# A decoder layer in float32: the up-projection in three one-pass products of split operands

### Which function is being tuned?

```python
h = rms_norm(x, attn_norm_w)
q, k, v, bg, cg, u = split(h @ w_in)                 # 1024 -> 2304
attn = sliding_window_attention(rms(q), rms(k), v, sinks)
conv = bg * causal_dwconv3(cg * u, conv_mix_w)
x = x + concat(rms_norm(attn), rms_norm(conv)) @ w_out
h = rms_norm(x, ffn_norm_w)
up = causal_dwconv3(h @ w_up, ffn_conv_w)            # w_up 1024 x 5632
g, uu = split(up)
x = x + (silu(g) * uu) @ w_down                      # w_down 2816 x 1024
```

### Which lines change?

The up weights are split as the down weights were, each 128x1024 block into a rounded part (ScalarE) and a rest. Of the rests of up blocks Pool makes seven of eight from the seventh up tile on, VectorE the others and those of the down weights. Seven buffers of each kind hold the parts, five of them in space of tiles that are used up by then. The activations are split too. The first six up tiles take the activations without the row norm, as before; for the others Pool multiplies the activations by the norm, and ScalarE and VectorE split them again, so that VectorE convolves right out of PSUM with no multiplication by the norm. ScalarE makes the first tap of the gate half. A slot is free when the rests of its two blocks are made. The chunks are loaded in the order in which the blocks are used. The residual is transposed in passes 4 and 8 instead of at the end.

```diff
+RAW_TILES = 6
+PARTS = 7
 def chunk_order():
     order = [("tiles", t) for t in range(0, TILE_UP, 2)]
-    for i in range(NF // 2):
-        order += [("tiles", TILE_UP + 4 * i), ("tiles", TILE_UP + 4 * i + 2), ("down", 2 * i)]
-    return order
+    order += [("tiles", TILE_UP), ("tiles", TILE_UP + 2)]
+    for i in range(NF // 2 - 1):
+        order += [("tiles", TILE_UP + 4 * i + 4), ("down", 2 * i), ("tiles", TILE_UP + 4 * i + 6)]
+    return order + [("down", NF - 2)]
+def rest_engine(b):
+    kind, i = BLOCKS[b]
+    if b < 7:
+        return "pool" if b in (0, 2) else "dve"
+    return "dve" if kind == "down" or i % 8 == 7 else "pool"
+def subtract_rest(engine, b, done):
+    src, _, _ = raw_block(b)
+    engine.wait_ge(part_hi_out, b + 1)
+    engine.tensor_tensor(part_lo[b % PARTS][:, :], src, part_hi[b % PARTS][:, :].bitcast(F32),
+                         ALU.subtract).then_inc(done, 1)
...
 # SyncE, before a slot is refilled
-                    if kind == "tiles":
+                    if kind == "tiles" and first < TILE_UP:
                         sp.wait_ge(tile_done, first + 2)
                     else:
-                        sp.wait_ge(wd_hi_out, first + 2)
-                        sp.wait_ge(wd_lo_out, first + 2)
+                        for i in range(2):
+                            b = BLOCK_OF[...]
+                            sp.wait_ge(*rest_done(b))
...
 # Pool, after the squares of x1
+            subtract_rest(pool, 2, rest_by_pool)
+            pool.wait_ge(xg_lo_out, KT)
+            pool.wait_ge(x1_rms, 1)
+            for i in range(2):
+                half = slice(i * KT // 2, (i + 1) * KT // 2)
+                pool.tensor_tensor(x1g[:, half, :], x1g[:, half, :],
+                                   r_f[:, :].unsqueeze(1).broadcast_to((P, KT // 2, FW)), ALU.mult).then_inc(h_out, 1)
+            for b in range(7, len(BLOCKS)):
+                if rest_engine(b) == "pool":
+                    subtract_rest(pool, b, rest_by_pool)
...
 # ScalarE
+            def round_block(b):
+                src, came, value = raw_block(b)
+                act.wait_ge(came, value)
+                if b == SHARED_FROM:
+                    act.wait_ge(tile_done, N_IN)
+                if b >= PARTS:
+                    act.wait_ge(*block_used(b - PARTS))
+                act.activation(part_hi[b % PARTS][:, :], src, ACT.Copy).then_inc(part_hi_out, 1)
...
+                first_tap(f)
+                if f >= 1:
+                    round_gated(f - 1)
+                if len(ahead) == 3:
+                    for b in ahead[:2]:
+                        if b > 4:
+                            round_block(b)
+                act.wait_ge(ff_chain, chain_count(2 * f))
...
                 act.activation(silu_g[:, f % 2, :], acc_g[:, f % 2, :], ACT.Silu).then_inc(silu_out, 1)
+                round_block(ahead[-1])
...
 # TensorE
             def up(n):
-                product(UP[n % len(UP)][:, 0:FW], ("tiles", TILE_UP + n - n % 2), n % 2, lambda k: x1g[:, k, :],
-                        before=gained).then_inc(tile_done, 1)
+                pe.wait_ge(part_hi_out, b + 1)
+                for k in range(KT):
+                    if n == 0:
+                        pe.wait_ge(xg_lo_out, k + 1)
+                    w = hi[:, k * P:(k + 1) * P]
+                    pe.matmul(out, w, a_hi[:, k, :], start=k == 0, stop=False)
+                    pe.matmul(out, w, a_lo[:, k, :], start=False, stop=False)
+                pe.wait_ge(*rest_done(b))
+                for k in range(KT):
+                    mm = pe.matmul(out, lo[:, k * P:(k + 1) * P], a_hi[:, k, :], start=False, stop=k == KT - 1)
+                mm.then_inc(tile_done, 1)
...
 # VectorE, from the seventh up tile on out of PSUM
+                src = UP[n % len(UP)]
...
-                dve.tensor_scalar(acc, zt[:, 2:2 + OWN], taps[2], None, ALU.mult).then_inc(ff_chain, 1)
+                if part == 0:
+                    dve.wait_ge(tap_out, f + 1)
+                else:
+                    dve.tensor_scalar(acc, src[:, LOOK:FW], taps[2], None, ALU.mult).then_inc(ff_chain, 1)
```

More of the change, by code:

```diff
@@ L81, with split_blocks, rests_by @@
 RING = LAG + 2
+RAW_TILES = 6
+PART = KT * P
+PARTS = 7
+SHARED_FROM = 2
 def chunk_order():
     order = [("tiles", t) for t in range(0, TILE_UP, 2)]
-    for i in range(NF // 2):
-        order += [("tiles", TILE_UP + 4 * i), ("tiles", TILE_UP + 4 * i + 2), ("down", 2 * i)]
-    return order
+    order += [("tiles", TILE_UP), ("tiles", TILE_UP + 2)]
+    for i in range(NF // 2 - 1):
+        order += [("tiles", TILE_UP + 4 * i + 4), ("down", 2 * i), ("tiles", TILE_UP + 4 * i + 6)]
+    return order + [("down", NF - 2)]
 ORDER = chunk_order()
 CHUNK_OF = {key: n for n, key in enumerate(ORDER)}
+def split_blocks():
+    blocks = []
+    for f in range(NF):
+        blocks += [("up", 2 * f), ("up", 2 * f + 1)]
+        if f >= LAG:
+            blocks.append(("down", f - LAG))
+    return blocks + [("down", f) for f in range(NF - LAG, NF)]
+BLOCKS = split_blocks()
+BLOCK_OF = {key: b for b, key in enumerate(BLOCKS)}
+def rest_engine(b):
[3 more added lines that the diff above has]
+    return "dve" if kind == "down" or i % 8 == 7 else "pool"
+def rests_by(engine, b):
+    return sum(rest_engine(c) == engine for c in range(b + 1))
 def build(nc):
@@ L111, in build @@
         ring = [sbuf(f"ring{i}", [P, CHUNK]) for i in range(SLOTS)]
+        part_hi = [sbuf(f"part_hi{i}", [P, PART], F32R) for i in range(SHARED_FROM)]
+        part_lo = [sbuf(f"part_lo{i}", [P, PART], F32R) for i in range(SHARED_FROM)]
         coef = sbuf("coef_sb", [P, NCOEF])
@@ L118, in build @@
         xT = sbuf("xT", [P, KT, KW])
-        xg = sbuf("xg", [P, KT, KW])
-        xsq = sbuf("xsq", [P, KT, KW])
         x_sum = sbuf("x_sum", [P, KW])
@@ L124, in build @@
         r_xx = sbuf("r_xx", [P, KW])
[L125 to L136, removed]
         qn_h = sbuf("qn_h", [P, LOOK * GROUP])
         prob = sbuf("prob", [P, NQ, 2 * P])
-        probT = sbuf("probT", [P, 4, GROUP * P])
         mx = sbuf("mx", [P, NQ])
@@ L185, in build, with early_sbuf @@
         act_lo = sbuf("act_lo", [P, RING, OWN], F32R)
-        wd_hi = sbuf("wd_hi", [P, RING, D], F32R)
-        wd_lo = sbuf("wd_lo", [P, RING, D], F32R)
+        xg_hi = sbuf("xg_hi", [P, KT, FW], F32R)
+        xg_lo = sbuf("xg_lo", [P, KT, FW], F32R)
+        h_hi = sbuf("h_hi", [P, KT, FW], F32R)
+        h_lo = sbuf("h_lo", [P, KT, FW], F32R)
+        with ExitStack() as early:
+            def early_sbuf(name, shape):
+                return early.enter_context(nc.sbuf_tensor(name, shape, F32))
+            xg = early_sbuf("xg", [P, KT, KW])
+            xsq = early_sbuf("xsq", [P, KT, KW])
+            k_raw = early_sbuf("k_raw", [P, KW])
+            k_sq = early_sbuf("k_sq", [P, KW])
+            vT = early_sbuf("vT", [P, KW])
+            v_tok = early_sbuf("v_tok", [P, 3, P])
+            q_raw = early_sbuf("q_raw", [P, GROUP, FW])
+            q_sq = early_sbuf("q_sq", [P, GROUP, FW])
+            ln_k = early_sbuf("ln_k", [P, KW])
+            r_k = early_sbuf("r_k", [P, KW])
+            ln_q = early_sbuf("ln_q", [P, GROUP, FW])
+            r_q = early_sbuf("r_q", [P, GROUP, FW])
+            kn = early_sbuf("kn", [P, KW])
+            qn = early_sbuf("qn", [P, GROUP, FW])
+            probT = early_sbuf("probT", [P, 4, GROUP * P])
+        for i in range(SHARED_FROM, PARTS):
+            part_hi.append(sbuf(f"part_hi{i}", [P, PART], F32R))
+            part_lo.append(sbuf(f"part_lo{i}", [P, PART], F32R))
         out_sb = prob[:, :, :].rearrange("p h s -> p (h s)")[:, 0:D]
@@ L202, in build @@
         DOWN = bank[6:8]
-        TURNED_UP = 4
-        TURNED = [UP[(2 * NF - 1 - TURNED_UP) % len(UP)], SUM_F]
+        TURNED = SUM_F
+        TURN_AT = (4, 8)
         slot_in = [sem(f"slot_in{i}") for i in range(SLOTS)]
@@ L258, in build @@
         x1_gained = sem("x1_gained")
+        xg_hi_out = sem("xg_hi_out")
+        xg_lo_out = sem("xg_lo_out")
+        h_out = sem("h_out")
+        h_hi_out = sem("h_hi_out")
+        h_lo_out = sem("h_lo_out")
+        tap_out = sem("tap_out")
+        part_hi_out = sem("part_hi_out")
+        rest_by_pool = sem("rest_by_pool")
+        rest_by_dve = sem("rest_by_dve")
         x1_squared = sem("x1_squared")
@@ L269, in build @@
         act_lo_out = sem("act_lo_out")
-        wd_hi_out = sem("wd_hi_out")
-        wd_lo_out = sem("wd_lo_out")
         down_done = sem("down_done")
@@ L287, in conv_tile, with raw_block, rest_done, block_used @@
             return TILE_C + 3 * j + part
+        def raw_block(b):
+            kind, i = BLOCKS[b]
+            key = ("tiles", TILE_UP + i - i % 2) if kind == "up" else ("down", i - i % 2)
+            src, came, value = loaded(key)
+            return src[:, (i % 2) * PART:(i % 2 + 1) * PART], came, value
+        def rest_done(b):
+            engine = rest_engine(b)
```

(160 more changed lines are left out.)

### What did one profiled run look like?

One profiled execution on the slowest core, in us unless ns is written; L12 is line 12 of the kernel. 1 busy time (PEld: TensorE's weight loads), 2 busy tenths in 40 slices (PEclk: granted clock), 3 DMA queues, 4 the chain that ended last, 5 costly groups with the idle time before them and its releaser, 6 DMA issues.

```text
span 186.9 us, 3521 instructions; the slowest of 8 cores (185.1 to 186.9 us)
## 1 busy us (share of the span) xinstructions
PE 179.4 (96%) x1363; PEld 167.7 (90%) x1363; DVE 121.8 (65%) x358; ACT 61.2 (33%) x140; POOL 9.0 (5%) x28
## 2 busy tenths in 40 slices
PE   7489999999999999999999999999999999999993
PEld 7268999799889999999999999999999999999981
DVE  0262210899416231499999999888888888888853
ACT  2221215086340142833333344222333333233130
POOL 1000000000020075000000000000000000000000
PEclk9999999999999999999999999999999999999999
DMA  5999999999977729999999999999999999500003
GB/s 100 180 407 347 331 337 349 344 344 331 351 252 231 226 77 330 294 335 331 342 340 342 347 324 356 338 344 337 309 321 333 289 326 300 221 0 0 4 0 112
DMA packets 8223, 50.38 MB, mean 270 GB/s; under 512 B 912, under 2 KB 1296, under 8 KB 2448
## 3 DMA queue, kind: packets, MB, share of 16 engines
q1 hardware_dynamic: 7632, 49.29, 79.0%
q10 hardware_dynamic: 576, 0.88, 1.9%
HBM read 49.64 MB, written 0.52 MB: 268 GB/s over the span
## 4 chain that ended last, share of the span: by engine, by line
PE 92%; DMA 5%; SPq 1%; DVE 0%; DVEq 0%; issue 0%
PE bank L499 70%; PE bank L677 16%; DMA ring<-weights 5%; PE bank L535 1%; PE bank L581 1%; PE bank L524 1%; PE bank L570 0%; PE bank L690 0%; SPq L296 0%; PE bank L548 0%; PE bank L588 0%; PE bank L626 0%; PE bank L565 0%; SPq L298 0%; DVE prob L901 0%; PE bank L610 0%
## 5 line engine op out<-in xcount | busy, mean ns | idle before, releaser
L499 PEld LDWEIGHTS bank<-x1g,ring 128*128 128x128 f32 x704 | 81.9, 190 | 1.6
L499 PE MATMUL bank<-x1g,ring 128*128 128x130 f32 x704 | 82.2, 275 | 0.0
L499 PE MATMUL bank<-xg,ring 128*128 128x132 f32 (+2 forms) x288 | 42.1, 305 | 3.2 <-DMA ring<-weights 3.2
L499 PEld LDWEIGHTS bank<-xg,ring 128*128 128x128 f32 x288 | 37.8, 199 | 7.1 <-DMA ring<-weights 4.3
L882 DVE TENSOR_TENSOR wd_lo<-ring,wd_hi 128x1024 fp32r<-128x1024 f32 x22 | 26.8, 1220 | 3.5 <-ACT wd_hi L465 3.5
L465 ACT ACTIVATE wd_hi<-ring 128x1024 fp32r<-128x1024 f32 x22 | 22.8, 1041 | 0.0
L677 PE MATMUL bank<-wd_hi,act_hi 128*128 128x512 f32 x44 | 19.1, 434 | 0.0
L478 ACT ACTIVATE act_hi<-gated 128x128 fp32r<-128x128 f32 x22 | 6.8, 311 | 36.9 <-DVE gated L891 36.9
L677 PE MATMUL bank<-wd_hi,act_lo 128*128 128x512 f32 x44 | 17.4, 395 | 0.0
L476 ACT ACTIVATE silu_g<-acc_g 128x128 f32<-128x128 f32 x22 | 6.8, 310 | 32.1 <-DVE acc_g L875 32.1
L677 PE MATMUL bank<-wd_lo,act_hi 128*128 128x512 f32 x44 | 17.2, 390 | 0.0
(11 more groups left out here) (116 smaller groups left out, 116.6 us busy)
## 6 DMA issues: line engine op xcount, KB each, us to landing
ring<-weights SPq DMA_DIRECT2D x45, 1024.0 KB, 10.7
xT<-x_cols SPq DMA_DIRECT2D x2, 257.0 KB, 7.1
xT<-x_cols ACTq DMA_DIRECT2D x2, 257.0 KB, 8.8
ring<-weights SPq DMA_DIRECT2D x2, 256.0 KB, 8.0
ring<-weights SPq DMA_DIRECT2D x1, 512.0 KB, 10.5
const_sb<-const SPq DMA_DIRECT2D x1, 256.5 KB, 10.0
out_rows<-prob ACTq DMA_DIRECT2D x1, 256.0 KB, 2.6
out_rows<-prob SPq DMA_DIRECT2D x2, 128.0 KB, 1.9
```

The costliest lines, as they stand in the source:

```text
L499: mm = pe.matmul(out, w[:, (t * KT + k) * P:(t * KT + k + 1) * P], rhs(k), start=k == 0, stop=k == KT - 1)
```

### What were the times without the change?

| | before |
|---|---|
| time, median of 3 runs | 189.9 us (188.97 to 190.08) |
| profiled execution, span of the slowest core | 186.9 us |
| TensorE busy | 179.4 us (96%) |
| VectorE busy | 121.8 us (65%) |
| ScalarE busy | 61.2 us (33%) |
| Pool busy | 9.0 us (5%) |
| DMA | 50.38 MB, mean 270 GB/s |
| chain that ended last | 70% float32 products (L499), 16% down products (L677), 5% first weights |

### What was expected?

The prediction took TensorE, busy without a gap from 73 us, to set the time: 189.9 - 12.5 (faster passes) + 4 (given back) = about 181 us. It forecast 180.5 us, between 169 and 195 with 8 chances in 10.

### What happened to the run time?

The kernel now needs 37.7% more time.

The changed kernel takes 261.3 us (median of 4 runs, 259.4 to 270.6) against 189.6 us: a ratio of 1.377, 95% interval 1.371 to 1.383. The profiled execution spans 260.1 us on its slowest core. I had forecast 180.5 us.

A forecast was written before the change was run, and what follows sets the result against it.

The forecast's parts named there:

- The price of a product: TensorE's feed-forward loop: at 63 ns a one-pass product, a pass takes 4.4 instead of 4.97 us, 12.5 us less.
- What ScalarE, VectorE and Pool can bear: Feed-forward loop: ScalarE needs about 4.1 us a pass, VectorE about 4.0, Pool 4.2, against TensorE's 4.4.
- 2 us for all passes together: Feed-forward loop: four engines near one pace will not mesh perfectly, so 2 us are given back.
- Pool beside VectorE: Pool's subtraction of 1024 columns takes 2.4 us; the feared case, beside a busy VectorE, is over 3 us.
- 2 us for the normed activations: Where Pool, ScalarE and VectorE make the normed activations one after another: 2 us more given back.
- The way to the other side: Loop: Pool's subtraction over 3 us, or unhidden weight loads at 80 ns a product; a pass 5.3 us, kernel 199 us.

The follow-up runs named there:

- the reordering: The changed kernel with VectorE's rests of a pass put behind that pass's second convolution and gating instead of ahead of them: 253.8 us, ratio 1.336.

### Why was the prediction wrong?

The change made the kernel slower, 261.3 against 189.6 us, mainly because a one-pass product is paced by the load of its 128 weight columns and not by its stream. It costs 111 ns; with half of the weight columns it cost 62 ns, with about half of the streamed columns still 111. An up tile went from 16 loads, two for each full-precision product, to 24, from 1.87 to 2.68 us, and TensorE's pass from 4.97 to 6.74 us: 22 x 1.77 = 39 of the 72 us. In the loop TensorE was busy without a gap. Most of the rest is the clock, which fell to half after a stall at the start, and the helpers' lag at the end. The helpers would have been a limit about as near: with full-precision products and a mended order the kernel still took 228.7 us.

- **The price of a product: this step failed.** The prediction took 63 ns from a group of eight records with 64 weight columns, 29 ns apart by a rounded 0.4 us, and doubled it to 58. Those were other products (plain float32, 64 columns wide, 4 streamed), and none of the rows that it read showed a load of 128 columns with a shorter stream beside it. Why those loads came so much closer than half of 111 ns was not tried. A record of a full-precision product hid its load: its 117 ns are as long as two streams of 130 columns (2 x 58 ns by the prediction's own figure), and the load is no longer than that (worked out, not tried by itself).
- **What ScalarE, VectorE and Pool can bear: this step failed as well.** The prediction added up each engine's work (4.1, 4.0 and 4.2 us a pass), gave back 2 us for all passes together, and left out that they wait for one another in a ring: gating, the rounding of the product and of three weight blocks, the last one's rest, the second convolution, the next gating. It takes 7.3 us a pass. With full-precision products of the rounded parts put back, and the rests still made, the kernel took 251.5 us and TensorE waited. With VectorE's rests put behind the gating, and one-pass products, it took 253.8 us and TensorE's pass was the limit; with both, 228.7. As the two limits lie close to each other, taking either away shows little.
- **Pool beside VectorE: seen as a risk, but in the wrong place.** The prediction feared a subtraction of over 3 us on Pool; it took 2.42 us at the median, as estimated, and 2.74 on average. What was missed is the other direction: while it runs, VectorE's small operations on two SBUF operands stand still, and 0.29 us becomes 1.3 to 2.2. With Pool's subtractions cut to 8 columns, on top of full-precision products and the rests behind the gating, the kernel took 195.0 instead of 228.7 us, and these operations 0.29 us. The Trainium skill's GPSIMD Engine Reference, section 1. Specifications, says that Pool's SBUF interfaces are shared with VectorE, with contention for VectorE's instructions in a two-port mode or with two SBUF inputs; the trace agrees as to two inputs, and shows the size.
- **The same hold cost the clock at the start.** The split of the last activations (128x130) took 2.50 us beside Pool's rest of the third up block, TensorE stood still for 2 us, and the granted clock went from 1.00 to 0.50 (of 2.4 GHz, so 1.2) for over 40 us on the slowest core. With that rest moved to VectorE, on top of the reordering, 253.3 became 241.1 us. The prediction gave back 2 us for the normed activations, which are made later, and nothing for this split or the clock. The products have a part in it: with full-precision products and the rests behind the gating, the clock was 0.89 from 80 to 90 us after the same stall, and 0.50 with one-pass products (slowest cores).
- **The way to the other side** that the prediction named, weight loads that are not hidden, at 80 ns a product and 199 us, was the right mechanism with too small a number: at 111 ns, 48 products and 1.38 us of down products are 6.7 us a pass; 22 x 1.77 us alone gives 229.

The sum: TensorE was busy for 241.3 us, 62 more than before (179.4). 39 us are the products' pace. About 21 us are the clock, an estimate from the trace: it stood at 0.50 from 80 to 122 us, and at that clock a product took about 0.21 us instead of 0.11. TensorE's idle time rose from 7.5 to 18.8 us, with 2.2 us from 76 to 80 and 9.5 us behind 240, where the helpers finished late. The runs bear this out: putting VectorE's rests behind the gating took away 7.3 us (260.5 to 253.3), and removing the hold at the start 12.2 more (253.3 to 241.1). That is less than the clock's 21 us, as on the slowest cores the clock fell again later, to 0.80 over 10 us and 0.68 over 20 on the profiled one, 8 us by the same estimate. What one-pass products would give with one load for both halves of the activations, a stream of 260 columns, wasn't tried, nor one-pass products with Pool's subtractions cut.

### What carries over to other kernels?

Before splitting a matrix product into one-pass pieces, count the weight loads: with 128 weight columns and 130 streamed ones each piece paid 111 ns for its load, so three pieces lost to one full-precision product with two. Work that is dealt out to helpers is to be summed along the ring in which they wait for each other, not by engine. And Pool is no free engine beside VectorE: its elementwise work is to lie where VectorE has nothing short and urgent that works from SBUF alone.

### What did the runs show of the hardware?

- In float32r a load of 128 weight columns is hidden behind a stream only if that is as long: 111 ns between products with 130 or 66 columns, 230 ns with 512 columns. With 64 weight columns and 130 streamed it was 62 ns.
- VectorE's operations out of PSUM (the convolution's, 0.35 us) kept their time while Pool subtracted; those with two SBUF operands were held, 0.29 us up to 2.50. So was, with the hold at the start removed, a tap's multiplication of one SBUF tile by a column: up to 2.45 us, at best 0.29.
- With 66 columns streamed instead of 130 the granted clock averaged 0.67 instead of 0.91 and the kernel took 333.7 us: with less to compute it was slower. Why the clock stayed low there was not tried.
- After a stall of about 2 us at 76 to 80 us the granted clock fell to 0.50 with either kind of product. With full-precision products (and the rests behind the gating) it was back at 0.95 from 82 to 84 us; with one-pass products it stayed at 0.50 until 122 us (slowest cores). Without the stall it stayed at 1.00 from 80 to 90 us on all eight.
